# A new way to the low part of x in the output projection, and another order on GpSimd

## Chip, cores and metric

One core of a Trainium2 chip. The metric is device time in microseconds (us) of one execution; the kernel before has a median of 1089.86 us over 3 runs (1089.72 to 1090.27).

## What is computed

A two-layer encoder on x of 512 tokens by 1024 channels, all in fp32. Cut to what matters here:

```python
for l in range(DEPTH):
    h = _rmsnorm(x, g_mix[l])
    ...                                   # two head groups give `mixed`
    x = x + mixed @ w_out[l]              # the output projection
    h = _rmsnorm(x, g_ffn[l])
    z = _dwconv_centred(h @ w_up[l], conv_w[l], conv_b[l])   # 2 x 2816 channels
    z_gate, z_val = jnp.split(z, [D_FF], axis=-1)
    x = x + (jax.nn.silu(z_gate) * z_val) @ w_down[l]
return _rmsnorm(x, g_final)
```

## The kernel before

**Products in three parts.** Each fp32 operand is split into a high part, rounded to fp32r, and a low part, the rest. A product is then three matmuls: high by high, high by low, low by high. High parts of weights are made on ScalarE (`high_*`, L980), low parts on GpSimd (`low`, L591: the raw slab minus its high part, both in SBUF, 128x1024). Four slots hold the split slabs in a ring, so a unit's high part may be made once the products four units earlier are done.

**x tiles.** x is kept channel-major as 8 tiles of 128 channels by 512 tokens. After the output projection has added to tile m (VectorE, `out_add`, L1461), ScalarE makes `xg_hi` = round(x times gain) (`out_gain`, L726), and VectorE makes the low part from x again (`out_low`, through `gain_lo`, L1224):

```python
dve.scalar_tensor_tensor(out=xg_lo[:, w], in0=x[:, w], scalar=gains_sb[...],
                         in1=xg_hi[:, w].bitcast(F32), op0=ALU.mult,
                         op1=ALU.subtract).then_inc(xg_ready, 1)
```

Even tiles take 256 of the 512 tokens, odd tiles all. Squares for the norm (`out_square`) are made on ScalarE and added up on VectorE.

**The up projection** works on quads, 2x2 blocks of weights and of x, by seven products instead of eight (Strassen-Winograd). The units of a quad are called A11, A12, A22 (slabs) and S1 to S4 (sums of slabs, built by adding DMAs that GpSimd issues: `add_s1`, `add_s2`, `add_s3`, `first_s4`, `add_s4`). On the x side there are b11, b21, b22 (from xg) and T1 to T4, sums of pairs of x tiles: ScalarE writes the pair times gain (`scale_pair`), GpSimd forms the sums (`combine(k)`, four small operations, L611 to L616), ScalarE their high parts (`t_high(k)`, L959 and L961), VectorE their low parts (`t_low(k)`, L1467 and L1471). k runs over 4 pairs of tiles.

**The first quad of a layer** overlaps with the output projection's end. Its order is `FIRST_ORDER` = A11, A12, S4, S1, S2, A22, S3. TensorE (`first_products`) does A11 (with the even x tiles) and A12 (odd tiles), each pair as soon as its tile's low part is there (L2013 waits on `xg_ready`), then the spread of the norm, S4, and then S1 with T1, S2 with T2, A22 with T4, each first for three pairs of tiles and then for the last; S3 comes at the end. Every unit is 24 matmuls of 256 columns. Waits in front of S3 and S2 are for ScalarE's copies of finished banks (`copy`, L1045). After it come quads 1 and 2, a down projection, four quads, a down projection, four quads, a down projection.

**Queues.** Each engine runs its own list in an order written out by hand; semaphores tie them. GpSimd's list around the change was: low part of N_OUT+6 (the output projection's seventh slab), add_s2, combine(1), N_OUT+7, first_s4, A11, add_s3, A12, combine(2), S4, add_s1 (of quad 1), S1, S2, combine(3), A22, S3, add_s2 (of quad 1), then quad 1. SP's list issues loads after waiting for low parts; after `load_a12(L, 1)` it waits for T1's low parts and the last `combine`, issues `load_s2(L, 1)`, and then waits for the low part of S2.

**Banks.** PSUM has four banks `acc` for products and four banks `sides`; `y[0]` to `y[3]` are the `sides` banks. At the end of the output projection one of them collects the squares (`ssq_part`), and `y[0]` and `y[1]` are other ones.

Of the kernel before, what the change touches and what calls it, by code (L numbers as in the profile page):

```python
# [55 lines left out]
PART_QUADS = (range(0, FIRST_QUADS), range(FIRST_QUADS, FIRST_QUADS + KP), range(FIRST_QUADS + KP, QUADS))  # L56
PART_TILES = (FIRST_TILES, KT, KT)

FIRST_ORDER = (A11_, A12_, S4_, S1_, S2_, A22_, S3_)
SKIPPED = 3  # L60

QUAD_UNIT, QUAD_SLAB, DOWN_UNIT, DOWN_SLAB = [], [], [], []
# [71 lines left out]
def encoder(nc, xT, slabs, rank_w, gate_w, gate_b, spatial_w, spatial_b, ln_gb, gains, gla_gain, conv, consts, outT):  # L134
    with ExitStack() as ctx:
# [3 lines left out]
        def sem(name):  # L139
            return ctx.enter_context(nc.semaphore(name))  # L140
# [91 lines left out]
        def raw(j):  # L232
            return w_raw[:, j * SLAB:(j + 1) * SLAB]
# [99 lines left out]
        s4_added = [sem(f"s4_added{i}") for i in range(2)]  # L333
        s2_loaded = [sem(f"s2_loaded{i}") for i in range(2)]
        s2_added = [sem(f"s2_added{i}") for i in range(2)]
        a12_again = sem("a12_again")
        second_loaded = [sem(f"second_loaded{m}") for m in range(SECOND)]
        pair_scaled, t1_raw_done, t2_done, t_raw_done = (sem("pair_scaled"), sem("t1_raw_done"), sem("t2_done"),
                                                      sem("t_raw_done"))
# [35 lines left out]
        def _(sp):  # L375
# [5 lines left out]
            def low_of(L, unit):  # L381

                sp.wait_ge(lo_done, L * NU + (unit + 1 + RING))
# [27 lines left out]
            def load_first_part(L):  # L411

                load_a21(L, 0)
                load_a11(L, 0)
                load_s2(L, 0)
                load_a12(L, 0)
                low_of(L, N_OUT + RING + 1)
                load_a11(L, 1)
                load_a21(L, 1)
                low_of(L, N_OUT + RING + 2)  # L420
                sp.dma_start(raw(2), block(L, 0, 2)).then_inc(a12_again, 16)
                low_of(L, N_OUT + RING + 3)
                load_a22(L, 0)
                low_of(L, unit_of(0, S4_))
                load_a12(L, 1)
                sp.wait_ge(t1_ready, (L + 1) * KP)
                sp.wait_ge(t_raw_done, (L + 1) * KP)
                load_s2(L, 1)
                low_of(L, unit_of(0, S2_))
                load_a21(L, 2)  # L430
                load_s2(L, 2)
                load_a12(L, 2)
                low_of(L, unit_of(0, A22_))
                load_a22(L, 1)
                low_of(L, unit_of(0, S3_))
                load_a11(L, 2)
                low_of(L, unit_of(1, S2_))
                load_down(L, 0, 1)
                low_of(L, unit_of(1, A22_))
                load_a22(L, 2)  # L440
                low_of(L, unit_of(1, S3_))
                load_down(L, 0, 0)
                low_of(L, unit_of(1, S4_))
                load_down(L, 0, 2)
                low_of(L, unit_of(2, S2_))
                load_a21(L, 3)
                low_of(L, unit_of(2, A22_))
                load_down(L, 0, 3)
                low_of(L, unit_of(2, S3_))
                load_a11(L, 3)  # L450
                low_of(L, unit_of(2, S4_))
                load_s2(L, 3)
                load_a12(L, 3)
                for m in range(RING, KT):
                    low_of(L, DOWN_UNIT[0] + m - RING)
                    load_down(L, 0, m)
# [111 lines left out]
        def _(pool):  # L568
# [103 lines left out]
            for L in range(DEPTH):  # L672
                at = L * NU
                low_slabs(at + (RING if L == 0 else 0), at + N_OUT + RING)
                low(L, N_OUT + 4, raw(0))
                add_s1(L, 0)
                low(L, N_OUT + 5, raw(1))
                combine(L, 0)
                low(L, N_OUT + 6, raw(2))
                add_s2(L, 0)  # L680
                combine(L, 1)
                low(L, N_OUT + 7, raw(3))
                first_s4(L)
                low_of_quad(L, 0, A11_)
                add_s3(L, 0)
                low_of_quad(L, 0, A12_)
                combine(L, 2)
                low_of_quad(L, 0, S4_)
                add_s1(L, 1)
                low_of_quad(L, 0, S1_)  # L690
                low_of_quad(L, 0, S2_)
                combine(L, 3)
                low_of_quad(L, 0, A22_)
                low_of_quad(L, 0, S3_)
                add_s2(L, 1)
                for d in range(LAST + 1):
                    last = PART_QUADS[d][-1]
                    for q in PART_QUADS[d]:
                        if q:
                            low_quad(L, q, q < last)  # L700
                    for m in range(KT):
                        if d == LAST and m == RING:
                            break
                        low(L, DOWN_UNIT[d] + m, second[m] if d and m < SECOND else raw(m % RING))
                        if d < LAST and m == 3:
                            add_s1(L, last + 1)
                        if d < LAST and m == 5:
                            add_s2(L, last + 1)
                low_slabs(at + NU - RING, at + NU)
# [3 lines left out]
        def _(act):  # L713
# [15 lines left out]
            def square(m, r, buffer, of=sq):  # L729
                act.activation(of[buffer], x[:, bass.ds(m * S, S)], ACT.Square).then_inc(sq_done, 1)  # L730

            def emit(m, j, r, x_count, final_norm_after, of=sq, n=S):

                act.wait_ge(*x_count)
                on_its_own(act)
                if not final_norm_after:
                    gain_hi(m, r, n)
                act.wait_ge(ssq_added, r * KT + m - 1)
                on_its_own(act)
                square(m, r, j % 2, of)  # L740
                if final_norm_after:
                    with act.If(r < 2 * DEPTH):
                        gain_hi(m, r)
# [61 lines left out]
            with act.Fori(0, DEPTH) as L:  # L805
# [158 lines left out]
                def out_gain(m):  # L964
                    act.wait_ge(x_done, L * NX + m + (1 + RING))
                    on_its_own(act)
                    gain_hi(m, L * 2 + 1, S if m % 2 else H)

                def out_square(m):
                    act.wait_ge(ssq_added, (L * 2 + 1) * KT + m - 1)  # L970
                    on_its_own(act)
                    square(m, L * 2 + 1, m % 2, ffn_sq)

                def out_tile(m):
                    emit(m, m, L * 2 + 1, (x_done, L * NX + m + (1 + RING)), False, ffn_sq, S if m % 2 else H)

                def high(unit, source):

# [156 lines left out]
                for m in range(RING):  # L1135
                    act.wait_ge(acc_ready, L * NU + (N_OUT + m + 1))
                    act.wait_ge(raw_loaded[m], 16 * (L * LOADS[m]) + 16 * (N_FFN // RING))
                    split_hi(m)
                    out_tile(m)
                    if m % 2:  # L1140
                        scale_pair(m // 2)
                    elif m:
                        t_high(m // 2 - 1)
                t_high(1)
                high_a11(0)
                out_gain(4)
                high_a12(0)
                out_gain(5)
                scale_pair(2)
                out_square(4)  # L1150
                out_square(5)
# [1 line left out]
                high_s4(0)  # L1153
                out_square(6)
                t_high(2)
                high_s1(0)
                out_gain(7)
                out_square(7)
                high_s2(0)
                scale_pair(3)  # L1160
                copy(0, A11_, 1, u3_copy)
                high_a22(0)
# [1 line left out]
                root("ffn_spread", stdT_done, L * NSIDE + NSIDE, rstdT[:, :], 1.0 / D, S)  # L1164
                high_s3(0)
                high_s1(1)
                copy(0, S1_, 3, p5_copy)
                copy(0, S2_, 1, u2_copy)
                high_a11(1)
                high_a12(1)  # L1170
                centre(0, 0)
# [45 lines left out]

        @block.vector
        def _(dve):
            def gain_lo(m, r, n=S):  # L1220

                w = bass.ds(m * S, n)
                dve.wait_ge(xg_hi_done, r * KT + m + 1)
                dve.scalar_tensor_tensor(out=xg_lo[:, w], in0=x[:, w], scalar=gains_sb[:, bass.ds(r * KT + m, 1)],  # L1224
                                         in1=xg_hi[:, w].bitcast(F32), op0=ALU.mult,
                                         op1=ALU.subtract).then_inc(xg_ready, 1)
# [42 lines left out]
            with dve.Fori(0, DEPTH) as L:  # L1269
# [338 lines left out]
                    add_to_x(L * NU + (N_OUT + m), m, m % RING)  # L1608

                def out_low(m):  # L1610
                    gain_lo(m, L * 2 + 1, S if m % 2 else H)

                def out_square(m):
                    add_square(m, L * 2 + 1, m % 2, ffn_sq)

                for m in range(RING):
                    out_add(m)
                    out_low(m)
                    out_square(m)
                    if m == 2:  # L1620
                        t_low(0)
                t_low(1)
                out_add(4)
                out_add(5)
# [98 lines left out]
        def _(pe):  # L1723
# [59 lines left out]
            for L in range(DEPTH):  # L1783
# [249 lines left out]
                def first_products():  # L2033
# [18 lines left out]
                    pe.wait_ge(ssq_added, (L * 2 + 2) * KT)  # L2052
                    spread("ffn_spread", ssq[:, :])
                    product(2, unit_of(0, S4_), b22, True)
                    product(3, unit_of(0, S1_), t1, True, early, t1_pair)
                    pe.wait_ge(copied, L * QUADS * COPIES + 1)
                    product(1, unit_of(0, S2_), t2, False, early, t_pair)
                    pe.wait_ge(c11_added, L * QUADS + 1)
                    product(0, unit_of(0, A22_), t4, True, early)
                    product(3, unit_of(0, S1_), t1, False, late, t1_pair)  # L2060
                    product(1, unit_of(0, S2_), t2, False, late, t_pair)
                    product(0, unit_of(0, A22_), t4, False, late)
                    pe.wait_ge(copied, L * QUADS * COPIES + 3)
                    product(1, unit_of(0, S3_), t3, False)

                def up_products(d, q):
# [179 lines left out]
```

## Time and profile before

| | |
|---|---|
| median of 3 runs | 1089.86 us |
| the profiled execution's own time | 1089.5 us |
| its span in the profile | 1087.7 us |
| TensorE matmul busy | 1064.4 us (98%) |
| VectorE busy | 613.1 us (56%) |
| ScalarE busy | 589.9 us (54%) |
| GpSimd busy | 721.4 us (66%) |
| mean granted TensorE clock | 0.994 |

The profile is of one execution. In its tables PE is TensorE, DVE VectorE, ACT ScalarE, POOL GpSimd, and SP the engine that issues loads. Matmuls are pipelined, so that the start of one to the start of the next is the time that counts, not the length printed for one. The two layers run the same program; times below are of the first layer, the second repeats it 533 us later.

### The profile page before, as it was taken

The page shows a single profiled execution, that of the slowest core. Times are in us where ns is not written, and L with a number is a line of the kernel's source. Part 1 is how long each engine was busy: PE and PEld are TensorE (multiplying, and loading weights), DVE is VectorE, ACT ScalarE, POOL GpSimd, SP SyncE. Part 2 cuts the span into 40 slices and gives each one's busy share as a digit, 9 for nine tenths or more (in the row PEclk, how much of TensorE's full clock was granted, in tenths as well). Part 3 has the DMA queues.
Part 4 walks back from the last instruction along what each step waited for, and adds up shares of the span by engine and source line. Part 5 has one row for each costly group of instructions (what it writes and reads, how often), then busy time and mean ns, then how long its engine had stood idle before and what let it go on. Part 6 is the DMA issues. An engine that isn't in the chain of part 4 may idle for free.

```text
span 1087.7 us, 19165 instructions
## 1 busy us (share of the span) xinstructions
PE 1064.4 (98%) x6924; PEld 956.8 (88%) x6924; DVE 613.1 (56%) x922; ACT 589.9 (54%) x828; POOL 721.4 (66%) x388
## 2 busy tenths in 40 slices
PE   9999999799999999999999999989999999999997
PEld 7788888799899989998878888869989998899986
DVE  4735757677245730676636368576661676136654
ACT  7835345575366633675548244456743674257641
POOL 5333338697899947995534332587969995789940
PEclk9999999899999999999999999999999999999999
DMA  8332146578788757972522222557759976689502
GB/s 302 98 97 79 59 140 151 169 171 221 177 210 235 196 155 170 206 171 95 181 80 80 80 77 73 174 122 191 190 159 258 214 172 193 160 192 234 153 20 78
DMA packets 49779, 168.08 MB, mean 155 GB/s; under 512 B 5776, under 2 KB 8592, under 8 KB 49680
## 3 DMA queue, kind: packets, MB, share of 16 engines
q1 hardware_dynamic: 36304, 119.61, 34.8%
q0 software_dynamic: 12672, 46.14, 23.1%
q8 instruction: 55, 0.90, 0.3%
q10 hardware_dynamic: 704, 1.07, 0.3%
q14 instruction: 44, 0.36, 0.1%
HBM read 141.64 MB, written 2.10 MB: 132 GB/s over the span
## 4 chain that ended last, share of the span: by engine, by line
PE 84%; DVE 4%; POOL 4%; issue 4%; ACT 3%; DMA 1%; SPq 0%; DVEq 0%; ACTq 0%; POOLq 0%
PE acc L2013 12%; PE acc L2016 12%; PE acc L2015 12%; PE acc L1727 11%; PE acc L1728 11%; PE acc L1729 11%; PE acc L1854 3%; PE acc L1856 3%; PE acc L1855 3%; POOL w_lo L591 2%; DVE arena L1540 1%; DVE xg_lo L1224 1%; PE sides L1824 1%; PE sides L1942 1%; PE sides L1926 1%
## 5 line engine op out<-in xcount | busy, mean ns | idle before, releaser
L591 POOL TENSOR_TENSOR w_lo<-w_raw,w_hi 128x1024 fp32r<-128x1024 f32 x108 | 276.9, 2671 | 54.1 <-ACT w_hi L980 38.2
L601 POOL TENSOR_TENSOR w_lo<-w_raw,w_hi 128x1024 fp32r<-128x1024 f32 x52 | 125.2, 2414 | 202.5 <-ACT w_hi L717 202.5
L2013 PE MATMUL acc<-xg_hi,w_hi 128*128 128x256 f32 x688 | 197.2, 287 | 10.9 <-DVE xg_lo L1224 10.9
L2015 PE MATMUL acc<-xg_lo,w_hi 128*128 128x256 f32 x688 | 195.4, 284 | 0.0
L2016 PE MATMUL acc<-xg_hi,w_lo 128*128 128x256 f32 x688 | 195.3, 284 | 0.0
L1727 PE MATMUL acc<-feat_hi,w_hi 128*128 128x512 f32 (+1 forms) x484 | 185.3, 383 | 1.0 <-DVE feat_lo L1476 1.0
L1728 PE MATMUL acc<-feat_lo,w_hi 128*128 128x512 f32 (+1 forms) x484 | 185.0, 382 | 0.0
L1729 PE MATMUL acc<-feat_hi,w_lo 128*128 128x512 f32 (+1 forms) x484 | 184.9, 382 | 0.0
L2013 PE MATMUL acc<-t_hi,w_hi 128*128 128x256 f32 x528 | 149.9, 284 | 2.4 <-ACT arena L1045 1.4
L2015 PE MATMUL acc<-t_lo,w_hi 128*128 128x256 f32 x528 | 149.4, 283 | 0.0
L2016 PE MATMUL acc<-t_hi,w_lo 128*128 128x256 f32 x528 | 149.4, 283 | 0.0
L2013 PEld LDWEIGHTS acc<-xg_hi,w_hi 128*128 128x128 f32 x688 | 132.9, 193 | 12.6 <-DVE xg_lo L1224 11.3
L1540 DVE SCALAR_TENSOR_TENSOR arena<-sides,conv_sb,arena 128x511 f32<-128x511 f32 x176 | 131.3, 746 | 15.1 <-DVE arena L1540 4.7
L2015 PEld LDWEIGHTS acc<-xg_lo,w_hi 128*128 128x128 f32 x688 | 132.8, 193 | 1.3 <-issue 1.0
L2016 PEld LDWEIGHTS acc<-xg_hi,w_lo 128*128 128x128 f32 x688 | 132.8, 193 | 0.0
L980 ACT ACTIVATE w_hi<-w_raw 128x1024 fp32r<-128x1024 f32 x100 | 104.6, 1054 | 44.0 <-PE acc L2016 26.0
L717 ACT ACTIVATE w_hi<-w_raw 128x1024 fp32r<-128x1024 f32 x62 | 66.2, 1071 | 111.1 <-PE acc L1729 75.2
L591 POOL TENSOR_TENSOR w_lo<-arena,w_hi 128x1024 fp32r<-128x1024 f32 x44 | 116.5, 2684 | 12.8 <-ACT w_hi L980 12.8
L1727 PEld LDWEIGHTS acc<-feat_hi,w_hi 128*128 128x128 f32 x484 | 91.0, 188 | 19.2 <-DVE feat_lo L1476 1.8
L1729 PEld LDWEIGHTS acc<-feat_hi,w_lo 128*128 128x128 f32 x484 | 91.0, 188 | 17.7
L1728 PEld LDWEIGHTS acc<-feat_lo,w_hi 128*128 128x128 f32 x484 | 91.0, 188 | 17.4
L2013 PEld LDWEIGHTS acc<-t_hi,w_hi 128*128 128x128 f32 x528 | 101.3, 192 | 3.5 <-ACT arena L1045 1.8
(194 smaller groups left out, 2157.0 us busy)
## 6 DMA issues: line engine op xcount, KB each, us to landing
w_raw<-slabs SPq DMA_DIRECT2D x144, 512.0 KB, 4.4
arena<-slabs SPq DMA_DIRECT2D x32, 512.0 KB, 4.5
mixer_sb<-slabs SPq DMA_DIRECT2D x26, 512.0 KB, 5.9
arena<-slabs POOLq DMA_DIRECT2D x24, 512.0 KB, 5.8
w_raw<-slabs POOLq DMA_DIRECT2D x20, 512.0 KB, 6.1
second_s<-slabs SPq DMA_DIRECT2D x12, 512.0 KB, 5.9
second_s<-arena POOLq DMA_DIRECT2D x12, 512.0 KB, 7.6
mixer_sb<-w_raw POOLq DMA_DIRECT2D x10, 512.0 KB, 7.9
```

The lines of the kernel that those rows point to most:

```text
L591: pool.tensor_tensor(lo, source, hi.bitcast(F32), ALU.subtract).then_inc(lo_done, counted(unit))
L601: pool.tensor_tensor(w_lo[:, w], w_raw[:, w], w_hi[:, w].bitcast(F32), ALU.subtract).then_inc(lo_done, 1)
L717: act.activation(w_hi[:, w], w_raw[:, w], ACT.Copy).then_inc(hi_done, 1)
L980: act.activation(weights(unit)[0], source, ACT.Copy).then_inc(hi_done, counted(unit))
L1540: dve.scalar_tensor_tensor(out=to, in0=of, scalar=conv_sb[:, bass.ds(coef + tap, 1)], in1=to, op0=ALU.mult, op1=ALU.add).then_inc(tapped[j ...
L1727: pe.matmul(out, wh, ah, start=first, stop=False)
L1728: pe.matmul(out, wh, al, start=False, stop=False)
L1729: return pe.matmul(out, wl, ah, start=False, stop=last)
L1854: pe.matmul(acc[t][:, :], ah, wh, start=(k == 0), stop=False)
L2013: pe.matmul(out, wh, xh, start=(first and k == 0 and r == 0), stop=False, skip_group_check=True)
L2015: pe.matmul(out, wh, xl, start=False, stop=False, skip_group_check=True)
L2016: last = pe.matmul(out, wl, xh, start=False, stop=(k == KP - 1), skip_group_check=True)
```

## The change

The low part of an x tile in the output projection is no longer made from x. ScalarE writes a copy of x times gain into the PSUM bank `y[m % 2]` ahead of `xg_hi`, and VectorE subtracts `xg_hi` from that copy. From tile 2 on, the copy waits for the low part of two tiles before. On VectorE `t_low(0)` goes from behind tile 2's squares to behind tile 3's addition. On ScalarE `out_gain(5)` goes ahead of A12's high part. On GpSimd `first_s4` goes ahead of the low part of N_OUT+7, and S2's low part ahead of add_s1 and S1's. S2 (with T2) and S1 (with T1) change places in `FIRST_ORDER`, on ScalarE, in the copies, in SP's wait and on TensorE; S3's products wait for two copies instead of three.

```diff
-FIRST_ORDER = (A11_, A12_, S4_, S1_, S2_, A22_, S3_)
+FIRST_ORDER = (A11_, A12_, S4_, S2_, S1_, A22_, S3_)
...
                 load_s2(L, 1)
-                low_of(L, unit_of(0, S2_))
+                low_of(L, unit_of(0, S1_))
...
                 combine(L, 1)
+                first_s4(L)
                 low(L, N_OUT + 7, raw(3))
-                first_s4(L)
                 low_of_quad(L, 0, A11_)
...
                 low_of_quad(L, 0, S4_)
+                low_of_quad(L, 0, S2_)
                 add_s1(L, 1)
                 low_of_quad(L, 0, S1_)
-                low_of_quad(L, 0, S2_)
                 combine(L, 3)
...
                 def out_gain(m):
                     act.wait_ge(x_done, L * NX + m + (1 + RING))
                     on_its_own(act)
-                    gain_hi(m, L * 2 + 1, S if m % 2 else H)
+                    n = S if m % 2 else H
+                    if m > 1:
+                        act.wait_ge(xg_ready, L * 16 + KT + (m - 1))
+                    act.activation(y[m % 2][:, 0:n], x[:, m * S:m * S + n], ACT.Copy,
+                                   scale=gains_sb[:, bass.ds((L * 2 + 1) * KT + m, 1)]).then_inc(gain_copied, 1)
+                    gain_hi(m, L * 2 + 1, n)
...
                 out_gain(4)
+                out_gain(5)
                 high_a12(0)
-                out_gain(5)
...
-                high_s1(0)
+                high_s2(0)
                 out_gain(7)
                 out_square(7)
-                high_s2(0)
+                high_s1(0)
                 scale_pair(3)
...
                 high_s1(1)
+                copy(0, S2_, 1, u2_copy)
                 copy(0, S1_, 3, p5_copy)
-                copy(0, S2_, 1, u2_copy)
...
                 def out_low(m):
-                    gain_lo(m, L * 2 + 1, S if m % 2 else H)
+                    n = S if m % 2 else H
+                    w = slice(m * S, m * S + n)
+                    dve.wait_ge(gain_copied, L * KT + m + 1)
+                    dve.wait_ge(xg_hi_done, L * 16 + KT + m + 1)
+                    dve.tensor_tensor(xg_lo[:, w], y[m % 2][:, 0:n], xg_hi[:, w].bitcast(F32),
+                                      ALU.subtract).then_inc(xg_ready, 1)
...
                 for m in range(RING):
                     out_add(m)
+                    if m == 3:
+                        t_low(0)
                     out_low(m)
                     out_square(m)
-                    if m == 2:
-                        t_low(0)
...
                     product(2, unit_of(0, S4_), b22, True)
-                    product(3, unit_of(0, S1_), t1, True, early, t1_pair)
                     pe.wait_ge(copied, L * QUADS * COPIES + 1)
                     product(1, unit_of(0, S2_), t2, False, early, t_pair)
+                    product(3, unit_of(0, S1_), t1, True, early, t1_pair)
                     pe.wait_ge(c11_added, L * QUADS + 1)
                     product(0, unit_of(0, A22_), t4, True, early)
+                    product(1, unit_of(0, S2_), t2, False, late, t_pair)
                     product(3, unit_of(0, S1_), t1, False, late, t1_pair)
-                    product(1, unit_of(0, S2_), t2, False, late, t_pair)
                     product(0, unit_of(0, A22_), t4, False, late)
-                    pe.wait_ge(copied, L * QUADS * COPIES + 3)
+                    pe.wait_ge(copied, L * QUADS * COPIES + 2)
                     product(1, unit_of(0, S3_), t3, False)
```

## Rows read from the trace of the kernel before

**Rows 1.** What TensorE waited for: total us, times, longest us.

```profile
PE acc L2013 <- DVE xg_lo L1224: 10.9, 2, 5.5
PE acc L2013 <- ACT arena L1045: 1.4, 2, 0.7
```

**Rows 2.** Timeline of TensorE: start us, us, instruction, [idle before, released by].

```profile
189.97 0.28 PE L2013 MATMUL acc<-xg_hi,w_hi 128*128 128x256 f32 x1
...
194.88 0.28 PE L2016 MATMUL acc<-xg_hi,w_lo 128*128 128x256 f32 x1
200.62 0.58 PE L2013 MATMUL acc<-xg_hi,w_hi 128*128 128x256 f32 x1 [5.46 <-DVE xg_lo L1224]
...
216.43 0.39 PE L2013 MATMUL acc<-t_hi,w_hi 128*128 128x256 f32 x1 [0.68 <-ACT arena L1045]
...
228.53 0.35 PE L2013 MATMUL acc<-t_hi,w_hi 128*128 128x256 f32 x1 [0.33 <-POOL w_lo L591]
```

**Rows 3.** Stretches: length; busy us of PE, PEld, DVE, ACT, POOL; clock, DMA.

```profile
200.00:203.00 3.00, 2.38 (x9) 1.86 (x9) 2.85 (x5) 0.69 (x1) 0.50 (x2) 0.50 0.35 70
203.00:206.00 3.00, 3.00 (x19) 2.48 (x18) 0.82 (x2) 1.04 (x3) 2.84 (x5) 0.76 0.01 3
```

**Rows 4.** Chain that ended last, the spread at the second layer's start.

```profile
557.17 0.86 PE sides L1776 x2
```

**Rows 5.** Timeline of VectorE.

```profile
195.27 5.30 DVE L1224 SCALAR_TENSOR_TENSOR xg_lo<-x,gains_sb,xg_hi 128x512 fp32r<-128x512 f32 x1 [1.42 <-ACT xg_hi L726]
...
231.59 0.69 DVE L1476 TENSOR_TENSOR feat_lo<-sides,feat_hi 128x512 fp32r<-128x512 f32 x1 [2.56 <-ACT feat_hi L1040]
```

**Rows 6.** Timeline of GpSimd.

```profile
170.51 0.87 POOL L632 DMA_DIRECT2D second_s<-arena  x1
...
189.73 0.74 POOL L616 TENSOR_TENSOR arena<-arena 128x256 f32<-128x256 f32 x1
192.10 2.42 POOL L591 TENSOR_TENSOR w_lo<-w_raw,w_hi 128x1024 fp32r<-128x1024 f32 x1 [1.63 <-ACT w_hi L980]
...
195.06 2.66 POOL L591 TENSOR_TENSOR w_lo<-arena,w_hi 128x1024 fp32r<-128x1024 f32 x1
197.38 2.63 POOL L591 TENSOR_TENSOR w_lo<-second_s,w_hi 128x1024 fp32r<-128x1024 f32 x1
202.51 0.73 POOL L611 TENSOR_TENSOR mixer_sb<-arena 128x256 f32<-128x256 f32 x1 [2.50 <-DVE t_lo L1471]
...
209.53 2.40 POOL L591 TENSOR_TENSOR w_lo<-arena,w_hi 128x1024 fp32r<-128x1024 f32 x1 [1.54 <-ACT w_hi L980]
...
215.49 2.38 POOL L591 TENSOR_TENSOR w_lo<-w_raw,w_hi 128x1024 fp32r<-128x1024 f32 x1 [2.74 <-ACT w_hi L980]
...
228.62 7.75 POOL L591 TENSOR_TENSOR w_lo<-w_raw,w_hi 128x1024 fp32r<-128x1024 f32 x3
```

**Rows 7.** Single lines, whole span: count, shortest/median/longest ns, first and last start us.

```profile
L1224 DVE SCALAR_TENSOR_TENSOR xg_lo<-x,gains_sb,xg_hi x32: 484/1182/5296, 6.3 to 728.4; 128x512 fp32r<-128x512 f32 x24, 128x256 fp32r<-128x256 f32 x8
...
L1476 DVE TENSOR_TENSOR feat_lo<-sides,feat_hi x44: 690/691/693, 231.6 to 1044.9; 128x512 fp32r<-128x512 f32 x44
...
L1471 DVE SCALAR_TENSOR_TENSOR t_lo<-arena,t_hi x8: 944/2265/2502, 168.9 to 739.7; 128x768 fp32r<-128x768 f32 x8
...
L952 ACT ACTIVATE arena<-x,gains_sb x16: 705/708/712, 163.3 to 730.3; 128x512 f32<-128x512 f32 x16
...
L1036 ACT ACTIVATE sides<-arena x44: 591/602/604, 226.2 to 1041.7; 128x512 f32<-128x512 f32 x44
```

**Rows 8.** DMAs that GpSimd issues: us from issue to landing.

```profile
second_s<-arena POOLq DMA_DIRECT2D x1, 512.0 KB, 8.1
...
DMA to landing us min/median/max: 5.3/7.0/10.1
```

**Rows 9.** Timeline of ScalarE.

```profile
192.75 0.83 ACT L961 ACTIVATE t_hi<-arena 128x768 fp32r<-128x768 f32 x1
193.49 1.04 ACT L980 ACTIVATE w_hi<-arena 128x1024 fp32r<-128x1024 f32 x1
```

More of the change, by code:

```diff
@@ L335, in encoder @@
         s2_added = [sem(f"s2_added{i}") for i in range(2)]
-        a12_again = sem("a12_again")
+        a12_again, gain_copied = sem("a12_again"), sem("gain_copied")
         second_loaded = [sem(f"second_loaded{m}") for m in range(SECOND)]
@@ L730, in square, with emit @@
                 act.activation(of[buffer], x[:, bass.ds(m * S, S)], ACT.Square).then_inc(sq_done, 1)
-            def emit(m, j, r, x_count, final_norm_after, of=sq, n=S):
+            def emit(m, j, r, x_count, final_norm_after, of=sq):
                 act.wait_ge(*x_count)
@@ L736, in emit @@
                 if not final_norm_after:
-                    gain_hi(m, r, n)
+                    gain_hi(m, r)
                 act.wait_ge(ssq_added, r * KT + m - 1)
@@ L972, in out_square @@
                     square(m, L * 2 + 1, m % 2, ffn_sq)
-                def out_tile(m):
-                    emit(m, m, L * 2 + 1, (x_done, L * NX + m + (1 + RING)), False, ffn_sq, S if m % 2 else H)
                 def high(unit, source):
@@ L1138, in _ @@
                     split_hi(m)
-                    out_tile(m)
+                    out_gain(m)
+                    out_square(m)
                     if m % 2:
@@ L1219, in _, with gain_lo @@
         def _(dve):
-            def gain_lo(m, r, n=S):
-                w = bass.ds(m * S, n)
+            def gain_lo(m, r):
+                w = bass.ds(m * S, S)
                 dve.wait_ge(xg_hi_done, r * KT + m + 1)
```

## The prediction

> **What bounds the kernel now.** I read the list of what TensorE waited for first, because the kernel's end is set by whether TensorE always has a product to do. One entry carries nearly everything: twice (once per layer) the line of the up-projection's high product, L2013, waited for a low part of the output projection's x made on VectorE at L1224, 10.9 us together [rows 1]. The next entry is a tenth of that: 1.4 us for a ScalarE copy [rows 1].
>
> Next the timeline of TensorE around that wait. Tiles 0 to 6 give 42 products from 189.97 to 194.88, which is 0.12 us each; then nothing until 200.62 [rows 2]. The view by stretches says what else it costs: the granted clock is 0.50 in the stretch from 200 to 203 and 0.76 in the next [rows 3], that is, TensorE falls to its 1.2 GHz level after the gap and takes some microseconds to come back. From 194.88 to the start of S3 at 216.43 there should have been 6 products of A12, the spread (0.86 us where the clock is full [rows 4]), 24 of S4 and 72 of S1, S2 and A22: 103 steps of 0.12 with the last one at 194.88, or 12.4 + 0.9 = 13.2 us. It took 21.55, so 8.3 us are lost per layer there: 5.5 of wait, 0.7 of waiting for the copies, and the rest at the lower clock.
>
> Then the timelines of VectorE and GpSimd say why. Tile 7's subtraction starts at 195.27 and lasts 5.30 [rows 5]. GpSimd has two low parts in a row from 195.06 to 200.01 [rows 6]; VectorE is finished 0.56 later. The same line takes 0.48 at its shortest [rows 7].
>
> **The change, part by part.**
>
> *The new low part.* The old operation reads x and xg_hi, both in SBUF. The new one reads a bank of PSUM and xg_hi. The nearest row is the up part's feat_lo: the same engine and operation, PSUM and SBUF in, SBUF out, 128x512: 690 to 693 ns over 44 of them [rows 7], one of them at 231.59 [rows 5], in the middle of three low parts in a row on GpSimd from 228.62 to 236.37 [rows 6]. So I take 0.69 for 5.30. Bounds: 0.69 from below, and, if the one SBUF operand were enough to be held up, the remaining part of a low part on GpSimd, 2.7, plus 0.69.
>
> *The copy in PSUM.* Eight more ScalarE instructions per layer, each ahead of its gain. To SBUF with the scale a 128x512 one takes 0.71; ScalarE into PSUM without a scale takes 0.60 [rows 7]. I take 0.7. Its cover is ScalarE's idle time, except for tile 7, where it stands in the chain.
>
> *GpSimd's order.* first_s4 goes ahead of the low part of N_OUT+7. It must wait for S2's addition, a DMA issued at 170.51 [rows 6] and landed 8.1 later [rows 8], at 178.6; before, it came one low part later. Now GpSimd stands at it with four low parts and combine(2) queued behind. Each is taken at 2.42 [rows 6]: DMA issue to 179.2, N_OUT+7 to 181.6 (TensorE wants it for its last projection tile, which ends at 189.97), A11 to 184.1, add_s3 to 185.0, A12 to 187.4, combine(2) four steps of 0.73 [rows 6] and some 0.1 of hand-over to 190.7. Before it ended at 190.47 [rows 6], so GpSimd loses only 0.2.
>
> *Tile 7's chain.* TensorE ends the projection at about 190.0; VectorE has tile 6 behind it by then and adds tile 7 by 190.9. But ScalarE has t_high(2) and high_s2 ahead of tile 7's gain: t_hi 0.83 after combine(2) gives 191.6, S2's high part 1.04 [rows 9] gives 192.6, copy 193.3, gain 194.0, subtraction 0.69 gives 194.7, with some 0.1 per hand-over 195.0. TensorE comes to it at 194.88 + 0.12 = 195.0. So the 5.5 us wait goes, with no reserve: it leaves 0 to 1 us. Waits of 0.33 and 0.68 are on record at 228.53 and 216.43 [rows 2], so a short wait is the nearest case, not the 5.5 one, and I take the clock as full.
>
> *T2 ahead of T1.* S2 takes S1's ring slot and place; products, loads and copies are as many as before. SP's wait for S1's low part has the same unit number as its wait for S2's had, and stands behind load_s2(1) in SP's queue, which now goes when combine(3) is done. The last copy wait falls from three copies to two: one copy of 0.6 less, of the 0.68 at 216.43.
>
> *What is late next.* GpSimd after combine(2): S4's low part to 193.1, S2's to 195.6, add_s1's issue 0.6, S1's to 198.6. combine(3) needs t_low(2), whose VectorE operation reads SBUF alone and takes 0.94 free, 2.27 at the median and 2.50 at most [rows 7]; it is issued about 196.0, beside S1's low part, so it ends at 198.9 at the latest and combine(3) at 202.1; A22's low part follows to 204.5. TensorE gets there with 195.7 + 0.9 + 60 x 0.12 = 203.8: a new wait of 0.7. Then 36 products, to 208.9, and S3 starts at about 209.2 instead of 216.43. On GpSimd, S3's low part waits for ScalarE's root and high part, some 3.8 us after combine(3) at 205.9, and ends at 208.4; add_s2 0.6; S1 of quad 1 starts at 209.0 instead of 215.49 [rows 6]. That is 6.5 earlier. From here GpSimd sets the pace, since it was already what TensorE waited for at S2 of quad 1 (228.53 [rows 2]); so of TensorE's 7.2 only 6.5 stay, and later stages, being the same, carry the shift to the layer's end. Both layers: 13.0.
>
> *Sum.* 1089.5 (the profiled execution's own time; the median of the runs is 1089.86, so the base is 0.4 low) - 13.0 = 1076.5.
>
> *Bounds.* GpSimd's idle time from combine(2) to S1 of quad 1 was 1.63 + 2.50 + 1.54 + 2.74 = 8.4 [rows 6]; its work there is unchanged, so no more than 8.4 per layer can come: 1072.7. On the other side a further 2.5 for t_low(2) or S1 per layer leaves 4.0: 1081.5.
>
> **A page's rule weighed.** The rows show VectorE's SBUF-only operations as the ones that wait: 2.27 at the median against 0.94 [rows 7]. The Trainium skill's "SBUF — State Buffer", section "Who interferes with whom", says that issue order decides which of the two is blocked. By it t_low(2), reaching its start during add_s1's issue, would go first and S1's low part would wait. By the rows alone combine(3) starts at 198.9; by this order at 198.6 + 0.94 = 199.5, 0.6 later per layer: 1077.7, inside the forecast.
>
> **Rivals.**
>
> *A. The PSUM operand does not free VectorE* (7 in 100). xg_hi and xg_lo still lie in SBUF. For it: the long L1224 rows. Against it: 44 feat_lo within 3 ns. Tile 7's subtraction, issued at 194.0, would end after S2's low part, 195.6 + 0.7 = 196.3: a wait of 1.3 that also delays t_low(2) behind S1's low part by about 1. Per layer 6.5 - 1.5 = 5.0: 1079.5.
>
> *B. The wait moves instead of going* (6 in 100, 3 of them no change). ScalarE now has the copies and two high parts ahead of tile 7, and t_low(2), with GpSimd's combine(3), comes behind tile 7's squares. For it: combine(3) is only 3.6 earlier in my sum than its 202.51 [rows 6]; were it as late as that, S1 of quad 1 would start at 212.6, 2.9 earlier than before: 1083.7. No change needs another 2.9, combine(3) at 205.4. Against it: nothing in the chain above is that late.
>
> *C. GpSimd stands at first_s4* (3 in 100, slower). Each microsecond that S2's addition lands after 178.6 moves combine(2), tile 7 and all behind it by one. The time is lost again from 178.6 + 6.5 = 185.1, that is, at a landing 14.6 after its issue, or about 12 if the wait also brings the clock loss of some 2 us back. Additions of the kind landed after 5.3 to 10.1 [rows 8]. At 10.1 it is 2.0 late: 1076.5 + 2 x 2.0 = 1080.5; at 15.6, 7.5 late, 1091.5.
>
> **How the numbers follow.** The forecast, 1072.7 to 1081.5, has 84 in 100; A lies inside its span; B and C make up the rest. 1076.5 is the likeliest. Less than 0.2% (2.2 us) can't be told from no change with this kernel. Range: 1072.7 to 1081.5. Faster 0.94 (the forecast, A and the first half of B), same 0.03 (the rest of B), slower 0.03 (C).
>
> **What would show it.** TensorE's wait for L1224 is gone, and no wait over 1.5 us stands in its place; tile 7's low part takes 0.69 and ends near 195; the granted clock stays 1.00 from 195 to 209; combine(2) ends near 190.7 and S1 of quad 1 starts on GpSimd near 209.0; S3 starts on TensorE near 209.2. Wrong: a 2 us low part (A), combine(3) at 202.5 (B), a GpSimd wait for a DMA ahead of N_OUT+7 beyond 1 us (C).

## The result, and the profile after

The changed kernel takes 1074.62 us at the median of 4 runs (1073.60 to 1076.07) beside 1089.92 us for the kernel before; the ratio is 0.9859, 95% interval 0.9846 to 0.9871. That is 15.3 us less; the prediction had 13.0 less, and 1076.5 as the likeliest time. The profiled execution of the changed kernel took 1073.97 us with a span of 1072.1.

First the list of what TensorE waited for (total us, times, longest us). The low parts of x, 10.9 us in [rows 1], are gone from it. No entry is above 1.4 in total, and the one wait longer than 0.5 (1.1, at the kernel's start) was there before.

```profile
PE acc L2022 <- POOL w_lo L591: 1.4, 4, 0.5
PE sides L1781 <- POOL ones_r L570: 1.1, 1, 1.1
PE acc L1736 <- DVE feat_lo L1479: 1.0, 2, 0.5
PE acc L1825 <- POOL w_lo L578: 0.4, 1, 0.4
PE acc L2022 <- ACT arena L1047: 0.4, 2, 0.2
```

TensorE's timeline, the two waits that answer to the last two of [rows 2]: S3 starts 8.1 us earlier, S2 of quad 1 7.64 earlier. No wait stands at tile 7.

```profile
208.33 0.39 PE L2022 MATMUL acc<-t_hi,w_hi 128*128 128x256 f32 x1 [0.20 <-ACT arena L1047]
...
220.89 0.36 PE L2022 MATMUL acc<-t_hi,w_hi 128*128 128x256 f32 x1 [0.50 <-POOL w_lo L591]
```

S2 of quad 1 in the second layer, in the kernel before and in the changed one: it starts 14.83 earlier, so the second layer adds 7.2.

```profile
761.35 0.36 PE L2013 MATMUL acc<-t_hi,w_hi 128*128 128x256 f32 x1 [0.30 <-POOL w_lo L591]
```

```profile
746.52 0.36 PE L2022 MATMUL acc<-t_hi,w_hi 128*128 128x256 f32 x1 [0.50 <-POOL w_lo L591]
```

The stretches that answer to [rows 3], with one more before them: the granted clock (the number behind the five engines) is 1.00 in each, where it was 0.50 and 0.76.

```profile
195.00:200.00 5.00, 5.00 (x39) 4.52 (x38) 1.31 (x2) 2.17 (x4) 4.84 (x5) 1.00 0.64 110
200.00:203.00 3.00, 3.00 (x27) 3.00 (x27) 1.81 (x1) 2.65 (x3) 2.65 (x2) 1.00 0.51 122
203.00:206.00 3.00, 3.00 (x27) 3.00 (x27) 3.00 (x2) 1.11 (x2) 1.81 (x1) 1.00 1.00 393
```

VectorE's timeline: tile 7's low part (was 5.30 from 195.27, [rows 5]) and the last operation of t_low(2). Below it all 16 low parts of the output projection (shortest/median/longest ns; 256 columns take 423, 512 columns 692).

```profile
192.46 0.69 DVE L1619 TENSOR_TENSOR xg_lo<-sides,xg_hi 128x512 fp32r<-128x512 f32 x1 [1.72 <-ACT xg_hi L726]
...
194.00 0.95 DVE L1474 SCALAR_TENSOR_TENSOR t_lo<-arena,t_hi 128x768 fp32r<-128x768 f32 x1
```

```profile
L1619 DVE TENSOR_TENSOR xg_lo<-sides,xg_hi x16: 423/558/692, 158.8 to 718.1; 128x256 fp32r<-128x256 f32 x8, 128x512 fp32r<-128x512 f32 x8
```

GpSimd's timeline, answering to [rows 6]: add_s2, first_s4, the end of combine(2), the low parts of S2 and S1 with add_s1 between them, the start of combine(3), and S1 of quad 1.

```profile
169.28 0.85 POOL L632 DMA_DIRECT2D second_s<-arena  x1
...
176.44 0.87 POOL L650 DMA_DIRECT2D w_raw<-second_s  x1 [0.83 <-DMA second_s<-arena]
...
188.03 0.73 POOL L616 TENSOR_TENSOR arena<-arena 128x256 f32<-128x256 f32 x1
...
191.19 2.42 POOL L591 TENSOR_TENSOR w_lo<-second_s,w_hi 128x1024 fp32r<-128x1024 f32 x1
193.55 0.86 POOL L625 DMA_DIRECT2D w_raw<-slabs  x1
194.16 3.04 POOL L591 TENSOR_TENSOR w_lo<-arena,w_hi 128x1024 fp32r<-128x1024 f32 x1
197.17 0.72 POOL L611 TENSOR_TENSOR mixer_sb<-arena 128x256 f32<-128x256 f32 x1
...
207.88 2.38 POOL L591 TENSOR_TENSOR w_lo<-w_raw,w_hi 128x1024 fp32r<-128x1024 f32 x1 [0.48 <-ACT w_hi L982]
```

S1 of quad 1 starts at 207.88 instead of 215.49, 7.6 us earlier. TensorE is 8.1 earlier at S3 and gives 0.46 back at S2 of quad 1, where it waits for GpSimd as before. So 7.6 stay in the first layer and 7.2 in the second, together 14.8 of the 15.6 us by which the span is shorter. The other 0.8 lies behind VectorE's last operation (3.4 us to the end of the span before, 2.6 after); no run shows what made it.

### The profile page after: what moved, and what is told of

The parts are those of the page before. It is cut to its first block, busy times and chain, and to the rows that moved or that the text cites. A ratio compares the mean times of both kernels' runs of the same rounds, so it can differ in the third digit from the quotient of the medians.

```text
span 1072.1 us, 19199 instructions
## 1 busy us (share of the span) xinstructions
PE 1061.3 (99%) x6924; PEld 954.8 (89%) x6924; DVE 584.5 (55%) x922; ACT 598.6 (56%) x844; POOL 720.4 (67%) x388
## 4 chain that ended last, share of the span: by engine, by line
PE 92%; POOL 3%; DVE 2%; ACT 1%; issue 1%; DMA 1%; SPq 0%; DVEq 0%; ACTq 0%
PE acc L1736 13%; PE acc L2022 13%; PE acc L2025 13%; PE acc L2024 13%; PE acc L1737 13%; PE acc L1738 13%; PE acc L1863 3%; PE acc L1865 3%; PE acc L1864 3%; POOL w_lo L591 2%; DVE arena L1543 1%; PE sides L1833 1%; PE sides L1935 1%; PE sides L1951 1%; DMA x<-xT 1%
```

## Experiments

Medians in us; "before" ran beside them each time.

| run | median | range | ratio to before (95%) |
|---|---|---|---|
| changed kernel | 1074.62 | 1073.60 to 1076.07 | 0.9859 (0.9846 to 0.9871) |
| the same, again | 1075.17 | 1074.02 to 1078.51 | 0.9869 (0.9853 to 0.9886) |
| copy only | 1078.93 | 1078.70 to 1078.97 | 0.9896 (0.9879 to 0.9912) |
| order only | 1078.80 | 1078.39 to 1078.92 | 0.9894 (0.9878 to 0.9911) |
| copy in SBUF | 1078.28 | 1078.00 to 1079.02 | 0.9891 (0.9875 to 0.9908) |
| T1 first | 1075.38 | 1073.92 to 1075.94 | 0.9859 (0.9843 to 0.9876) |
| no gap | 1075.45 | 1074.70 to 1076.65 | 0.9868 (0.9853 to 0.9883) |
| late pairs early | 1074.56 | 1073.34 to 1077.14 | 0.9857 (0.9843 to 0.9870) |
| and root behind | 1074.56 | 1072.37 to 1076.26 | 0.9855 (0.9841 to 0.9868) |
| combine(3) ahead | 1076.03 | 1075.34 to 1078.50 | 0.9877 (0.9860 to 0.9893) |
| all three | 1074.94 | 1072.97 to 1076.05 | 0.9853 (0.9837 to 0.9870) |
| first_s4 late | 1074.90 | 1074.50 to 1075.02 | 0.9858 (0.9842 to 0.9875) |
| gap before two | 1075.61 | 1074.78 to 1077.04 | 0.9863 (0.9847 to 0.9879) |

**Copy only.** The kernel before with the new `out_gain` and `out_low` and nothing else.

> The kernel before with nothing but the copy in PSUM and the subtraction from it; every order as before (GpSimd still makes S1's and S2's low parts in a row). Theory 1, the operand in PSUM frees VectorE: tile 7's low part takes 0.69 us beside the two low parts in a row, TensorE's 5.5 us waits are gone, 1074 to 1080 us. Theory 2, the order on GpSimd is what counts: a low part of more than 2 us and a wait of TensorE stay, 1084 us or more.

1078.93 us, inside theory 1's range. Tile 7's low part takes 0.69 (it starts at 194.48 beside the low parts of S1 and S2 in a row), so theory 2 falls. But some 4 us are missing beside the changed kernel. VectorE's, GpSimd's and TensorE's timelines of that run:

```profile
195.68 3.35 DVE L1473 TENSOR_TENSOR xg_lo<-mixer_sb,xg_hi 128x256 fp32r<-128x256 f32 x1
```

```profile
193.68 2.71 POOL L591 TENSOR_TENSOR w_lo<-arena,w_hi 128x1024 fp32r<-128x1024 f32 x1
196.04 2.70 POOL L591 TENSOR_TENSOR w_lo<-second_s,w_hi 128x1024 fp32r<-128x1024 f32 x1
200.04 0.75 POOL L611 TENSOR_TENSOR mixer_sb<-arena 128x256 f32<-128x256 f32 x1 [1.30 <-DVE t_lo L1477]
```

```profile
205.66 0.35 PE L2024 MATMUL acc<-t_hi,w_hi 128*128 128x256 f32 x1 [1.41 <-POOL w_lo L591]
```

The next VectorE operation with both operands in SBUF, the first of t_low(2), is caught instead: 3.35 us behind the two low parts. combine(3) then starts at 200.04 instead of 197.17, and TensorE waits 1.41 for A22's low part.

Of these 2.87 us, GpSimd's wait for t_low(2) is only 1.30. The rest was there before: GpSimd ends the two low parts at 198.74, the changed kernel at 197.20. VectorE's timelines show where that begins, first in this run, then in the changed kernel:

```profile
167.85 2.46 DVE L1477 SCALAR_TENSOR_TENSOR t_lo<-arena,t_hi 128x768 fp32r<-128x768 f32 x1 [0.63 <-ACT t_hi L961]
170.23 0.68 DVE L1467 TENSOR_TENSOR x<-x,acc 128x512 f32<-128x512 f32 x1
```

```profile
168.29 0.69 DVE L1464 TENSOR_TENSOR x<-x,acc 128x512 f32<-128x512 f32 x1 [1.49 <-PE acc L1738]
...
169.53 0.95 DVE L1474 SCALAR_TENSOR_TENSOR t_lo<-arena,t_hi 128x768 fp32r<-128x768 f32 x1
```

In the old order t_low(0) stands ahead of tile 3's addition, is held up itself (2.46 instead of 0.95), and makes that addition 1.9 late; combine(1) is 1.9 late after it (174.36, not 172.50) and S4's low part 2.0 (190.72, not 188.72). No run undid the moves of t_low(0) and of out_gain(5) by themselves, so what each is worth is not shown.

**Order only.** The changed kernel with the old `gain_lo` and no copies.

> The changed kernel with the old low part (x times gain minus the high part, both operands in SBUF) and no copies; all new orders kept. Theory 1: tile 7's low part starts about 191.2 and has to wait for the end of S2's low part, 2 to 3 us long, ending about 194.5, TensorE waits 0 to 1.5 us, other low parts are long as well; 1076 to 1084 us. Theory 2: the order is enough, the time is that of the changed kernel, 1074 to 1075 us.

1078.80 us, inside theory 1's span; the order alone is not enough, but it removes most of the wait too. Tile 7's low part, then what TensorE waited for it:

```profile
193.58 2.70 DVE L1222 SCALAR_TENSOR_TENSOR xg_lo<-x,gains_sb,xg_hi 128x512 fp32r<-128x512 f32 x1 [2.72 <-ACT xg_hi L726]
```

```profile
196.34 0.39 PE L2012 MATMUL acc<-xg_hi,w_hi 128*128 128x256 f32 x1 [1.18 <-DVE xg_lo L1222]
```

It waits for one low part (S2's, 193.32 to 195.73) and gets in while GpSimd issues add_s1. This is the case that rival A describes: a wait of 1.3 and 10.0 us less than before (1079.5) were worked out for it, a wait of 1.18 and 11.7 us less than the kernel before beside it (1078.80) are measured. But tile 7's wait is not all that this run loses. GpSimd stands much longer at first_s4, for S2's addition to land, than in the changed kernel (0.83):

```profile
178.65 0.87 POOL L650 DMA_DIRECT2D w_raw<-second_s  x1 [3.29 <-DMA second_s<-arena]
```

The addition was issued 1.0 later, behind early low parts that are still held up, and landed 8.1 after its issue instead of 6.9; combine(2) ended at 191.01 instead of 188.76.

**Copy in SBUF.** The changed kernel with the two buffers in SBUF.

```diff
-act.activation(y[m % 2][:, 0:n], ...)
+act.activation((u3_copy, u2_copy)[m % 2][:, 0:n], ...)
```

> The changed kernel with the copy of x times gain written to two SBUF buffers instead of two PSUM banks; the operation on VectorE is the same subtraction. Theory 1: low parts beside a busy GpSimd last up to some 3 us again (0.42 and 0.69 in the changed kernel), time as with the old low part, 1076 to 1084 us. Theory 3, the simpler operation is what is fast: 0.42 and 0.69 stay, 1074 to 1075 us.

1078.28 us. The lines of that run, even and odd tiles (shortest/median/longest ns): same operation, same lengths where GpSimd is quiet, up to 3.5 us where it is not. Theory 3 falls: what frees VectorE is the operand in PSUM, not the simpler operation.

```profile
L1620 DVE TENSOR_TENSOR xg_lo<-u_copy,xg_hi x8: 426/1374/3523, 158.9 to 715.8; 128x256 fp32r<-128x256 f32 x8
L1620 DVE TENSOR_TENSOR xg_lo<-arena,xg_hi x8: 678/692/2145, 163.6 to 721.5; 128x512 fp32r<-128x512 f32 x8
```

**T1 first.** `FIRST_ORDER` and all that follows it back to S1 ahead of S2; add_s1 still between the two.

> The changed kernel with S1 and T1 ahead of S2 and T2 again, on every queue; S3 waits for three copies again; the rest kept. Theory 1: S3's wait for a copy grows by 0.5 to 0.7 us per layer, and most of it is given back at S2 of quad 1, where TensorE waits for GpSimd anyway: 1074.5 to 1075.5 us. Rival: T2 ahead is worth its 0.6 us per layer or more: 1075.8 to 1078 us.

1075.38 us, not to be told from the changed kernel. TensorE's timeline in that run says where the copy goes:

```profile
208.79 0.39 PE L2022 MATMUL acc<-t_hi,w_hi 128*128 128x256 f32 x1 [0.69 <-ACT arena L1047]
```

In the first layer S3 waits 0.69 instead of 0.20 and starts at 208.79, and S2 of quad 1 starts at 220.87, as in the changed kernel (220.89). The 0.5 us is given back at the wait for GpSimd. In the second layer S2 of quad 1 comes 2.0 later than there (748.57), for another reason: t_low(1) takes 3.87 and t_low(2) 3.69, of which more below. T2 ahead is worth nothing that these runs can tell.

**The changed kernel again**, for comparison on one chip.

> The changed kernel itself, for comparison on one chip with the runs beside it: 1074 to 1076 us.

1075.17 us. The profiled execution (1074.96) differs from the first one of the same kernel. t_low(2) on VectorE, first and second layer, and S1's low part on GpSimd beside it:

```profile
194.51 3.83 DVE L1474 SCALAR_TENSOR_TENSOR t_lo<-arena,t_hi 128x768 fp32r<-128x768 f32 x1
...
720.63 0.95 DVE L1474 SCALAR_TENSOR_TENSOR t_lo<-arena,t_hi 128x768 fp32r<-128x768 f32 x1
```

```profile
194.84 2.68 POOL L591 TENSOR_TENSOR w_lo<-arena,w_hi 128x1024 fp32r<-128x1024 f32 x1
...
720.77 3.06 POOL L591 TENSOR_TENSOR w_lo<-arena,w_hi 128x1024 fp32r<-128x1024 f32 x1
```

The same program, two outcomes: either VectorE goes first (0.95, and S1's low part lasts 3.06) or GpSimd does (2.68, and VectorE needs 3.83). In this first layer combine(3) starts at 198.48 and TensorE waits 0.72 at A22. GpSimd also stood 2.03 at first_s4 there (the addition landed after 8.1), beyond the 1 us that the prediction named as the sign of rival C; combine(2) ended at 189.55. Counted from t_low(0), S2 of quad 1 comes 1.3 later in this layer than in the second, where neither happened. What made one other execution take 1078.51 is not known, since it has no profile.

**No gap.** add_s1 behind S1's low part.

> The changed kernel with add_s1 issued behind S1's low part, so that S4's, S2's and S1's low parts follow each other without a gap. Theory 1 (whoever starts first holds the other up): t_low(2), ready at 193.7, is held up until S1's low part ends near 196.0, its first half lasts 2.4 us, and S1's low part falls from 3.04 to 2.7 us or less; combine(3) still starts near 197.2, TensorE is as early as before: 1074 to 1076 us. Rival, without the gap t_low(2) is late as in the run with the copy alone (combine(3) near 200): 1077 to 1079 us.

1075.45 us, the time as expected by theory 1, but not its way: S1's high part was not there yet, GpSimd waited 0.45 for it, and t_low(2) went first in both layers (0.95; S1's low part 3.15). GpSimd had its gap after all.

**Gap before two.** add_s1 ahead of S2's low part, so that S2 and S1 do follow each other.

> The changed kernel with add_s1 issued ahead of S2's low part, so that S2's and S1's low parts follow each other with VectorE's t_low(2) ready in the middle. If two in a row hold VectorE up: t_low(2) lasts until S1's low part ends near 197, combine(3) starts near 198.3 in every layer, TensorE waits some 0.7 us at A22: 1075.5 to 1077 us. If the order of low parts is without effect: 1074 to 1075 us.

1075.61 us, at the lower end; the profiled execution, 1077.04, is the slowest of the four. VectorE's timeline, first and second layer:

```profile
193.88 3.34 DVE L1470 TENSOR_TENSOR xg_lo<-mixer_sb,xg_hi 128x256 fp32r<-128x256 f32 x1
...
721.87 3.32 DVE L1470 TENSOR_TENSOR xg_lo<-mixer_sb,xg_hi 128x256 fp32r<-128x256 f32 x1
```

t_low(2) is held up in both layers; combine(3) starts at 198.24 in the first. TensorE waits 1.38 at A22 in the second layer and not at all in the first. The second layer differs in an earlier operation too, t_low(1), which takes 0.96 in the first:

```profile
702.91 3.94 DVE L1474 SCALAR_TENSOR_TENSOR t_lo<-arena,t_hi 128x768 fp32r<-128x768 f32 x1 [2.20 <-ACT t_hi L961]
```

The price of two low parts in a row is less than the runs of one kernel differ.

**first_s4 late.** Back behind the low part of N_OUT+7.

> The changed kernel with first_s4 behind the low part of N_OUT+7 again. GpSimd's wait of 0.83 to 2 us for S2's addition to land goes, combine(2) ends near 188.5 either way, and the time is that of the changed kernel, 1073.5 to 1075.5 us. If that order was worth something: 1076 us or more.

1074.90 us, as expected: GpSimd's wait for the landing is gone, and 0.85 of waiting for A11's high part stands in its place; combine(2) ends at 188.78. t_low(2) is held up in both layers of the profiled execution (3.68 and 3.69), t_low(1) takes 2.26 in both, and the time is still the changed kernel's.

**Late pairs early.** S2's and S1's last pairs ahead of A22.

```diff
+product(1, unit_of(0, S2_), t2, False, late, t_pair)
+product(3, unit_of(0, S1_), t1, False, late, t1_pair)
 pe.wait_ge(c11_added, L * QUADS + 1)
-product(0, unit_of(0, A22_), t4, True, early)
-product(1, unit_of(0, S2_), t2, False, late, t_pair)
-product(3, unit_of(0, S1_), t1, False, late, t1_pair)
-product(0, unit_of(0, A22_), t4, False, late)
+product(0, unit_of(0, A22_), t4, True)
```

> The changed kernel with the last pair of S2 and of S1 ahead of all of A22, so that S2's slot and S1's bank come free 2 us earlier. If the pace from quad 1 on is set by GpSimd's start of S1 of quad 1 (207.88, which waited 0.48 us for a high part behind S2's last products), it starts near 207.2, S3's wait for a copy goes, and 0.6 us per layer is gained: 1.0 to 1.5 us less than the changed kernel. If TensorE's late pairs now wait for t_low(3), ending at 203.46, the gain shrinks to 0 to 0.5 us. Rival, GpSimd is not what sets the pace: S3's 0.2 to 0.5 us per layer alone.

1074.56 us beside 1075.17 on the same chip: 0.6 less, inside the spread of both, so none of the three cases is told from the others. In the profiled execution t_low(2) lost in the first layer (3.81), t_low(3) came late, and the late pairs waited 1.50 for it.

**And root behind.** The same with `high_s3(0)` ahead of `root` on ScalarE.

> The same with ScalarE's S3 high part ahead of the root (table load 1.28 and root 0.69 us), for which GpSimd waited 1.54 us. If GpSimd sets the pace: S3's low part starts near 202.7 instead of 204.2, S1 of quad 1 near 206.6, now after the load of S2 (1), and 1.2 us per layer is gained: 2 to 3 us less than the changed kernel. Rival, add_s2 stands at its load's landing, or nothing on GpSimd matters here: 1 us or less.

1074.56 us, missed: 2 to 3 us were expected and 0.6 measured, which is the rival's figure. In the profiled execution the two layers part. In the first, t_low(2) took 0.95, and GpSimd and TensorE do what was expected:

```profile
205.90 2.69 POOL L591 TENSOR_TENSOR w_lo<-w_raw,w_hi 128x1024 fp32r<-128x1024 f32 x1
```

```profile
219.70 0.38 PE L2022 MATMUL acc<-t_hi,w_hi 128*128 128x256 f32 x1 [0.43 <-ACT arena L1047]
```

S1 of quad 1 starts 2.0 earlier than in the changed kernel, S2 of quad 1 1.2 earlier, and TensorE's wait there is no longer for GpSimd. So GpSimd does set the pace there, but only for the first 1.2 us; after that ScalarE's copy is next. In the second layer t_low(1) took 4.03 and t_low(2) 3.68, and TensorE's late pairs waited 2.0 for t_low(3).

**combine(3) ahead.** combine(3) before S1's low part, to take the race away.

> The changed kernel with combine(3) ahead of S1's low part on GpSimd, so that GpSimd waits for t_low(2) and has nothing running when VectorE comes to it. If what is left of the spread is t_low(2) losing against S1's low part (0.95 us in some layers, 3.7 to 3.8 in others of the same program), it now lasts 0.95 in both layers, combine(3) starts near 195 instead of 197.2 or 198.5, S1's low part ends near 200.8, 0.7 us before its products; the spread of the runs narrows and the median is 1073 to 1075 us. If not: two lengths of t_low(2) stay, or S1's low part comes too late for TensorE, 1075 us or more.

1076.03 us, missed. t_low(2) does take 0.95 in both layers, but combine(3) waits 0.88 for ScalarE's pair, S1's low part ends at 201.04, and A22's, beside t_low(3), lasts 3.11; TensorE waits 0.32 there in both layers, and the spread of the runs is not narrower.

**All three.** combine(3) ahead, late pairs early and root behind together.

> The same with the last pairs of S2 and S1 ahead of A22 on TensorE and S3's high part ahead of the root on ScalarE. With t_low(3) 2 us earlier the late pairs no longer wait, GpSimd starts S1 of quad 1 near 206.0 in both layers (207.9 in the changed kernel) and TensorE waits at S2 of quad 1 for less than 0.3 us: 1071 to 1073 us, below every run of the changed kernel. If GpSimd is not what sets the pace: 1074 us or more.

1074.94 us, missed. t_low(2) takes 0.95 in both layers, but another operation is held up. VectorE's timeline of the profiled execution, t_low(1) beside the low part of N_OUT+7:

```profile
176.54 3.95 DVE L1474 SCALAR_TENSOR_TENSOR t_lo<-arena,t_hi 128x768 fp32r<-128x768 f32 x1 [2.20 <-ACT t_hi L961]
```

Tiles 4 to 7 are 1.8 to 1.9 us later than in the changed kernel, and S1 of quad 1 starts at 208.58.

This is a second race, and it is not new in this run. With first_s4 ahead of N_OUT+7's low part and the copies in PSUM, t_low(1) took 3.87 to 4.03 in 5 of the 18 profiled layers (both of this run, the second ones of T1 first, root behind and gap before two) and 0.96 in the other 13. It costs more than the first. Counted from the start of t_low(0)'s second half, TensorE starts S2 of quad 1 after 51.4 us where neither is lost (three of the changed kernel's four profiled layers), after 51.8 where t_low(2) alone is (first_s4 late), and after 53.4 and 53.6 where t_low(1) is held up too (T1 first, gap before two). With first_s4 late t_low(1) took 2.26 in both layers, and that version's four executions lie within 0.5 us, closer together than those of any other version that has both the copies in PSUM and the new orders; that this is the reason is not shown.

No version was found that is clear of the changed kernel's spread.

## Why the prediction held, by its steps

*The new low part: right.* 0.69 was taken and 0.69 measured, with all 16 between 423 and 692 ns. Shown by the copy in SBUF: the same operation without the PSUM operand reached 3523. The Trainium skill's "SBUF — State Buffer", section "Who interferes with whom", says that a VectorE instruction with at most one SBUF input, outside the 2-port performance modes, does not contend with GpSimd; this case's traces agree (423 to 692 ns with one operand in SBUF, up to 3523 with two). One reading was off, without a part in the sum: the 0.48 of [rows 7] is a row of 256 columns, and with tile 7's 512 the old operation takes some 0.75 where nothing holds it up.

*The copy: right.* It takes 0.67 to 0.69 for 512 columns against the 0.7 taken.

*Tile 7's chain: right in kind, 1.9 too late.* It ends at 193.15, not 195.0, because combine(2) ends at 188.76, not 190.7. The term that was mis-sized is add_s2's landing: I left its issue at 170.51 and its landing at 8.1. It was issued at 169.28, since the early tiles' low parts had been held up before as well (tile 0's took 2.23 and now takes 0.42), and it landed 6.9 us later. The landing is in part luck: in the second profile of the same kernel it took 8.1 again, and combine(2) ended at 189.55. (The 5.3 to 10.1 that rival C goes by are of add_s1's line; additions from add_s2's own line landed after 7.0 to 9.1 in the kernel before.)

*What is late next: right place, 1.1 too late.* Forecast 209.0 and measured 207.88 for S1 of quad 1, 209.2 and 208.33 for S3. The wait of 0.7 at A22 was absent in this execution and is there (0.72) in the second profile of the same kernel, where t_low(2) lost. What I took as the latest case, "ends at 198.9", is the one where it loses. Of the 1.9 that combine(2) was early, 1.1 were left at S1 of quad 1, because it waited 0.48 for its high part: ScalarE began that at 206.73, once TensorE was done with S2's last products, and the sum has no such term. So 6.5 per layer became 7.6 and 7.2. That is 1.8 of the 2.5 us between 1076.5 and the profiled execution's 1073.97; the rest is the 0.8 at the span's end, which the change does not explain.

*GpSimd's pace at quad 1: right.* Of TensorE's 8.1 at S3, 7.64 stay. But with the 0.48 at S1 the pace is in part TensorE's own.

*T2 ahead of T1: right that it brings next to nothing.* It was costed at one copy at S3; the first layer of the run with T1 first shows that copy and shows it given back.

*Not seen:* the two halves of the change overlap. Alone the copy brings 11.5 us and the order 11.7, both together 15.3. The operand frees the x tiles but not t_low(2), whose first half takes 3.35 with the copy alone; the order gives VectorE a gap, but with the old low part tile 7 uses it up and the first half of t_low(2) takes 2.42. With the copy alone t_low(0) makes all from tile 3 on late as well. The prediction's sum puts the whole gain down to the low part with the order as a cost, and has no term for the move of t_low(0); that is not so. Which of the moves carry the order's share is open: undoing T2 ahead, first_s4 ahead or the place of add_s1 alone changed nothing beyond the spread, and t_low(0) and out_gain(5) were not undone alone.

*The Trainium skill's rule on issue order, weighed there.* It would have VectorE go first where it starts first. In the records of this order (12 layers of 6 profiled executions: the changed kernel twice, T1 first, late pairs early, root behind, first_s4 late) VectorE's record starts first every time, by 0.13 to 0.34 us; it won 6 times (0.95) and lost 6 (3.68 to 3.83). The recorded starts therefore do not tell who wins, and what does stays open. The price that the prediction gave it has the wrong sign: where VectorE won, S1's low part grew by some 0.4 and not by 0.94, and combine(3) started 3.63 after add_s1's issue (second profile, second layer) against 4.25 where it lost (first layer), so 0.6 earlier, not later.

## What to carry to other kernels

When two engines hold each other up over operands in SBUF, as VectorE and GpSimd did here, the one on the critical path can be freed by having a third engine with idle time write one operand to PSUM. Then look for the next operations of the same kind in that queue, which inherit the hold-up, and ask what stands behind each: t_low(0) and t_low(1) delay the additions behind them by some 2 us, t_low(2) only some 0.4. A gap on the other engine (a DMA issue, a wait) can let such an operation in, but here it is decided by a race. So compare spreads and both layers before believing a median that is 1 us better.

## What the runs showed that I had not expected

A held-up VectorE operation did not get in between two of GpSimd's low parts that follow each other directly: it lasted over both (5.30 before, 3.35 in the run with the copy alone, 3.34 and 3.32 with the gap before two), but a DMA issue of 0.86 between them can be enough (2.70 with the order alone). So can a shorter pause: with all three, t_low(1) got in between the low parts of N_OUT+7 and A11, which start 2.69 apart there, where those that let nothing in start 2.3 to 2.4 apart. When VectorE goes first GpSimd pays less than VectorE does in the other case: the low part beside it takes 2.96 to 3.06 us instead of 2.65 to 2.69, while t_low(2) takes 3.68 to 3.83 instead of 0.95.
